# The last feed-forward of a two-layer decoder step: down units interleaved with up units into open PSUM sums

## The chip, the cores and the metric

One Trainium2 chip, eight NeuronCores, one program on all of them; the cores don't talk to each other. Each core computes 64 of the 512 prompt tokens and one of the eight sample sequences. The time is device microseconds of the slowest core.

## The reference, cut to what matters

Two layers (an mLSTM mixer, then sliding-window attention), each followed by a convolutional GLU. The change is in the second of these, the last block of the program:

```python
def conv_glu(h, conv_buf, w_up, conv_w, conv_b, w_down):
    up = h @ w_up
    g, u = up[..., :D_FF], up[..., D_FF:]            # D_FF = 2816
    gp = jnp.concatenate([conv_buf, g], axis=1)
    gc = conv_b
    for j in range(CONV_W):                          # 3 taps over time
        gc = gc + conv_w[j] * gp[:, j:j + T]
    y = (jax.nn.gelu(gc, approximate=False) * u) @ w_down
    return y, gp[:, T:]
...
hp = rmsnorm(xp, norm_ffn[i]); xp = xp + conv_glu(hp, ...)   # the same for the sample group
```

All inputs are fp32, the model is 1024 wide (8 tiles of 128 rows, KD) and the feed-forward 2816 wide (22 tiles, KF).

## The kernel before

**Units.** All weights come as 184 units of 128x1024 fp32 (512 KB), in the order in which TensorE uses them. SyncE loads unit n into one of seven buffers (`stage`) once unit n-7 has been split. ScalarE makes the high fp16 half (line 760), VectorE the low half (line 1027, `lo_ready`), both into one of 27 slots (`wA`, `wB`, `wC`). ScalarE waits until the unit that held the slot before has been used (`unit_used`). TensorE multiplies high by high, high by low and low by high, so a unit is 8 blocks of 128x128 and 24 matmuls (`fm`, line 331). In the last feed-forward each matmul has 76 columns.

**The last feed-forward** has 66 units, 118 to 183: 44 of `up1` (gate tile, u tile, gate tile, and so on, 22 pairs) and then 22 of `down1`. The elementwise chain of pair t is spread over the engines and over iterations: VectorE copies the gate tile out (`gate_in`, line 1261); GpSimd puts the history before it and saves its tail (lines 1519 and 1521); ScalarE applies the first tap (line 900); one iteration later VectorE applies two more taps (line 1265) and ScalarE the GELU (line 906); yet one later VectorE forms the product with the u tile (`product`, line 1253), ScalarE its high half (line 893, `hH`) and GpSimd its low half (line 1512, `hL`). An up tile takes one of seven PSUM banks in a ring (`ring`, `freed`) and gives it back after `gate_in` or `product`.

**The order of the splits** is written into the loops of ScalarE and VectorE. In iteration t they split up to unit 118 + 2t + `up_lead`, VectorE two units behind ScalarE (`LAG`). `up_lead` is 24 - 3t/4, so that most iterations split one unit and every fourth splits two. The rest is split in the loop over the eight down tiles.

**The down tiles** come after all up tiles. Tile m sums 22 blocks over k (2.75 units) in one bank; VectorE scales it into `ytmp` (line 1294) and adds it to the residual `xw` (line 1296), and SyncE stores it (line 1465).

Of the kernel before, what the change touches and what calls it, by code (L numbers as in the profile page):

```python
# [57 lines left out]
        ("kv", 4), ("aq", 8), ("sout", 8), ("up1", 2 * KF), ("down1", KF)]  # L58
SEG0, UNITS = {}, 0
for _name, _count in SEGS:  # L60
    SEG0[_name] = UNITS
    UNITS += _count

# [15 lines left out]
TILES = [("mout", KD), ("up0", 2 * KF), ("down0", KD), ("sout", KD), ("up1", 2 * KF), ("down1", KD)]  # L79
# [5 lines left out]
RES0 = {"mout": 0, "down0": KD, "sout": 2 * KD, "down1": 3 * KD}  # L85

# [19 lines left out]
def build(nc, I, O):  # L106
# [3 lines left out]
    with ctx:  # L110
# [33 lines left out]
        def row(name):  # L144
# [108 lines left out]
            "ac_tr", "ac_in", "k_in", "v_in", "ksq", "qsq", "krs", "qrs", "krss", "qrss",  # L253
# [36 lines left out]
        def tile_end(name, m):  # L290
# [6 lines left out]
            ends = [KF * (i + 1) % 8 != 0 for i in range(KD)]  # L297
            return down_done, sum(ends) * int(name[4:]) + sum(ends[0:m + 1])

        def freed(i):  # L300

            name = [n for n, _ in TILES if TILE0[n] <= i][-1]
            m = i - TILE0[name]
            if not name.startswith("up"):
                return fm_free, RES0[name] + m + 1
            return ff[int(name[2:])][("gate", "h32")[m % 2]], m // 2 + 1

        def up_lead(L, t):


            return 18 + t // 4 if L == 0 else LEAD1 - 3 * t // 4

        def down_lead(L, m):
            return 24 if L == 0 else 8
# [6 lines left out]
        def _(pe):  # L321
# [242 lines left out]
            def ffn(L, cols, q):  # L564
                name = f"up{L}"

                def tile_ready(k):
                    if k >= (5 if L == 0 else 6):
                        norm_sum(q, k)
                    pe.wait_ge(s["z_lo"], 8 * q + k + 1)  # L570

                for t in range(2 * KF):
                    o = ring(TILE0[name] + t)
                    fm(SEG0[name] + t, [o[:, 0:cols]], scaled(cols), k_wait=tile_ready if t == 0 else None)
                name = f"down{L}"
                for m in range(KD):
                    o = ring(TILE0[name] + m)[:, 0:cols]
                    k = 0
                    while k < KF:
# [4 lines left out]
                               k_wait=(lambda k: pe.wait_ge(ff[L]["hL"], k + 1)) if m == 0 else None)  # L584
# [3 lines left out]
                    if L == 0 and m:  # L588
                        norm_sum(1, m - 1)

# [23 lines left out]
            ffn(0, NW, 0)  # L614
# [125 lines left out]
            ffn(1, N1, 2)  # L740

        @block.scalar
        def _(act):
# [143 lines left out]
            def ffn(L, cols, q):  # L887
                up, f = SEG0[f"up{L}"], ff[L]
# [20 lines left out]
                for t in range(KF + 2):  # L909
                    lead = 2 * t + up_lead(L, t)  # L910
                    if t < KF:
                        first_tap(t)
                    if t < KF - 1 or L == 1:
                        splits(up + lead)
# [786 lines left out]
```

## Time and profile before

| | |
|---|---|
| runs | 488.43, 488.67, 509.99 us |
| median | 488.67 us |
| profiled execution, own time | 486.3 us |
| its span (slowest core, 7) | 484.8 us |
| spans of the eight cores | 478.1 to 484.8 us |
| busy: PE, VectorE, ScalarE, GpSimd | 90%, 74%, 61%, 20% |
| last feed-forward on core 7 | from about 402 us to the end |

The profiled execution stands 1.5 us above its span and 2.4 us below the median. Engine rows are of core 7. In a row, the first number is the start, the second the duration in us, then engine, line, operation, written tile and read tiles; brackets hold the idle time of the engine ahead of it and what ended it. "PEclk" is the granted TensorE clock as a share of 2.4 GHz.

### The profile page before, as it was taken

What the parts mean: (1) busy time and instruction counts of PE and PEld (TensorE: products, weight loads), DVE (VectorE), ACT (ScalarE), POOL (GpSimd) and SP (SyncE); (2) the same over time, 40 slices, a digit from 0 to 9 for tenths busy, and PEclk for the clock granted to TensorE, in tenths of its full rate; (3) what the DMA queues carried; (4) which work ended last, traced back from release to release, by engine and by line L of the source; (5) the groups of instructions that cost most, each with busy time, mean ns of one, the idle gap of its engine ahead of it and who ended that gap; (6) DMA issues with size and microseconds to landing.
All of it is one profiled execution on the core that took longest, in us unless ns stands there. A gap on an engine that the chain in (4) does not pass through costs nothing.

```text
span 484.8 us, 13501 instructions; the slowest of 8 cores (478.1 to 484.8 us)
## 1 busy us (share of the span) xinstructions
PE 434.1 (90%) x4795; PEld 366.3 (76%) x4795; DVE 360.0 (74%) x631; ACT 297.7 (61%) x524; POOL 96.3 (20%) x169
## 2 busy tenths in 40 slices
PE   0999999997998899999999999999973798878695
PEld 0789544467966599999999999997542588768595
DVE  1868868038745577799999998778478686999885
ACT  3946551106277457787777786657556477788851
POOL 1130000020000000355454460000100001675400
PEclk9999999988999999999999999999995588998888
DMA  7999954402904374989999978989618566899992
GB/s 189 316 321 314 273 149 127 135 1 74 302 30 122 126 191 152 269 251 272 297 263 269 293 224 273 312 243 254 210 39 276 153 204 184 265 284 295 281 290 49
DMA packets 29945, 103.94 MB, mean 214 GB/s; under 512 B 4469, under 2 KB 4885, under 8 KB 29752
## 3 DMA queue, kind: packets, MB, share of 16 engines
q1 hardware_dynamic: 29384, 101.26, 70.1%
q0 software_dynamic: 496, 1.83, 1.2%
q8 instruction: 39, 0.64, 0.6%
q14 instruction: 26, 0.21, 0.2%
HBM read 101.19 MB, written 2.13 MB: 213 GB/s over the span
## 4 chain that ended last, share of the span: by engine, by line
PE 78%; DVE 7%; issue 7%; ACT 4%; DMA 2%; DVEq 0%; ACTq 0%; SPq 0%; POOL 0%; POOLq 0%
PE PS L331 53%; PE PS L423 9%; DVE wC L1027 2%; PE PS L655 2%; PE PS L628 2%; PE PS L417 2%; DMA C<-in_cols 2%; PE PS L550 1%; PE PS L376 1%; ACT wA L760 1%; PE PS L508 1%; PE PS L510 1%; PE PS L705 1%; PE PS L716 1%; ACT acc L900 1%
## 5 line engine op out<-in xcount | busy, mean ns | idle before, releaser
L1027 DVE SCALAR_TENSOR_TENSOR wA<-stage,wA 128x1024 f16<-128x1024 f32 x80 | 97.2, 1231 | 18.6 <-DMA C<-in_cols 9.7
L760 ACT ACTIVATE wA<-stage 128x1024 f16<-128x1024 f32 x80 | 82.0, 1045 | 24.9 <-DMA stage<-in_w 15.5
L1027 DVE SCALAR_TENSOR_TENSOR wC<-stage,wC 128x1024 f16<-128x1024 f32 x76 | 91.4, 1231 | 0.3 <-ACT wC L760 0.3
L760 ACT ACTIVATE wC<-stage 128x1024 f16<-128x1024 f32 x76 | 77.4, 1045 | 7.4 <-DMA stage<-in_w 5.8
L331 PE MATMUL PS<-zH,wC 128*128 128x76 f16 (+1 forms) x800 | 76.9, 229 | 4.9 <-issue 3.5
L331 PE MATMUL PS<-hnH,wA 128*128 128x206 f16 (+2 forms) x448 | 61.3, 262 | 15.4 <-DVE hnL L1034 11.8
L331 PE MATMUL PS<-zL,wC 128*128 128x76 f16 (+1 forms) x400 | 73.0, 228 | 0.0
L331 PEld LDWEIGHTS PS<-zH,wC 128*128 128x128 f16 x800 | 60.3, 100 | 5.5 <-issue 5.4
L331 PEld LDWEIGHTS PS<-hnH,wA 128*128 128x128 f16 x448 | 41.6, 107 | 20.1 <-issue 16.9
L331 PE MATMUL PS<-hnL,wA 128*128 128x206 f16 (+2 forms) x224 | 48.5, 262 | 0.0
L331 PE MATMUL PS<-zH,wA 128*128 128x206 f16 (+1 forms) x432 | 45.7, 230 | 2.5 <-DVE zL L1240 0.8
L331 PE MATMUL PS<-zL,wA 128*128 128x206 f16 (+1 forms) x216 | 42.1, 229 | 0.0
L760 ACT ACTIVATE wB<-stage 128x1024 f16<-128x1024 f32 x28 | 29.4, 1049 | 19.3 <-PE PS L417 15.3
L331 PEld LDWEIGHTS PS<-zL,wC 128*128 128x128 f16 x400 | 40.4, 101 | 0.0
L1512 POOL TENSOR_TENSOR hL<-h,hH 128x206 f16<-128x206 f32 (+1 forms) x44 | 37.4, 851 | 11.5 <-ACT hH L893 11.3
L331 PE MATMUL PS<-hH,wA 128*128 128x206 f16 (+1 forms) x320 | 33.9, 235 | 4.2 <-POOL hL L1512 2.4
L1519 POOL COPY G<-C 128x2 f32<-128x2 f32 x44 | 15.7, 357 | 108.6 <-DVE G L1261 107.7
L900 ACT ACTIVATE acc<-G,C 128x206 f32<-128x206 f32 (+1 forms) x44 | 22.2, 505 | 24.0 <-POOL G L1519 15.3
L331 PEld LDWEIGHTS PS<-zH,wA 128*128 128x128 f16 x432 | 33.4, 97 | 3.4 <-issue 3.3
L1265 DVE SCALAR_TENSOR_TENSOR acc<-G,C,acc 128x206 f32<-128x206 f32 (+1 forms) x88 | 34.5, 392 | 0.2
L1027 DVE SCALAR_TENSOR_TENSOR wB<-stage,wB 128x1024 f16<-128x1024 f32 x28 | 33.9, 1222 | 0.9 <-ACT wB L760 0.7
L331 PE MATMUL PS<-hH,wC 128*128 128x76 f16 (+1 forms) x304 | 28.9, 228 | 3.1 <-DVE wC L1027 2.9
(311 smaller groups left out, 899.6 us busy)
## 6 DMA issues: line engine op xcount, KB each, us to landing
stage<-in_w SPq DMA_DIRECT2D x184, 512.0 KB, 5.9
xT<-in_x SPq DMA_DIRECT2D x3, 522.0 KB, 11.7
out_mem<-Cnew POOLq DMA_DIRECT2D x1, 1028.0 KB, 6.1
pmS<-in_cols SPq DMA_DIRECT2D x1, 588.0 KB, 14.0
xT<-in_x SPq DMA_DIRECT2D x2, 261.0 KB, 7.6
C<-in_mem SPq DMA_DIRECT2D x1, 514.0 KB, 18.6
C<-in_cols SPq DMA_DIRECT2D x1, 494.5 KB, 12.6
out_y<-xw SPq DMA_DIRECT2D x8, 37.0 KB, 3.2
```

Of the source, the lines that this page charges most:

```text
L331: m = nc.tensor.matmul(o, unit(a, n)[:, 128 * j:128 * (j + 1)], x, start=first and k == ks[0] and i == 0, stop=last and k == ks[-1] and i ...
L376: m = nc.tensor.matmul(o, (gwH, gwL)[a][:, k, :], x, start=k == 0 and i == 0, stop=k == KD - 1 and i == 2)
L417: m = nc.tensor.matmul(PS[0:40, V_BANK[c][tt], :], xs[:, 2 * u + kk, :], unit(a, n)[:, 512 * kk:512 * (kk + 1)], start=u == 0 and kk == 0 ...
L423: m = nc.tensor.matmul(PS[0:c1 - c0, V_BANK[c][tt], :], (hnH, hnL)[b][:, 2 * u + kk, c0:c1], unit(a, n)[:, 512 * kk:512 * (kk + 1)], start ...
L628: m = nc.tensor.matmul(PS[0:cn, tt, :], (zH, zL)[b][:, 2 * u + kk, c0:c0 + cn], unit(a, n)[:, 512 * kk:512 * (kk + 1)], start=u == 0 and k ...
L655: m = nc.tensor.matmul(PS[0:N1, 2 + c, :], (zH, zL)[b][:, 2 * u + kk, Q0:NW], unit(a, n)[:, 512 * kk:512 * (kk + 1)], start=u == 0 and kk ...
L760: nc.scalar.activation(unit(0, n), stage[:, n % STAGE, :], ACT.Copy, scale=WSCALE).then_inc(hi_ready, 1)
L900: nc.scalar.activation(acc[:, t % 3, 0:cols], G[:, t % 2, 2:2 + cols], ACT.Identity, bias=pff[:, t, 10 + L:11 + L], scale=pff[:, t, 4 + 3 ...
L1027: stt(out=unit(1, n), in0=stage[:, n % STAGE, :], scalar=WSCALE, in1=unit(0, n), op0=ALU.mult, op1=ALU.subtract).then_inc(lo_ready, 1)
L1265: stt(out=acc[:, t % 3, 0:cols], in0=G[:, t % 2, j:j + cols], scalar=pff[:, t, 4 + 3 * L + j:5 + 3 * L + j], in1=acc[:, t % 3, 0:cols], op ...
L1512: nc.gpsimd.tensor_tensor(hL[:, t, 0:cols], h32[:, t % 2, 0:cols], hH[:, t, 0:cols], ALU.subtract).then_inc(f["hL"], 1)
L1519: nc.gpsimd.tensor_copy(G[:, b, 2 + prompt:4 + prompt], pff[:, t, 2 * L:2 * L + 2]).then_inc(f["hist"], 1)
```

## The change

The 66 units of the last feed-forward become one list, `LAST`. Behind each pair of up units from pair 11 on, one down unit follows, in the order in which its h tiles come to be, if the last of them is at least four pairs old (`BEHIND`). So 11 down units lie among the up units and 11 behind them. Positions below count in this list: the pair of t=21 has 52 and 53, the down units behind it 54 to 65. The load order (`SOURCE`) follows it.

All eight down sums stay open at once, four side by side in each of two banks. One matmul with a zero operand opens each bank (`down_opened`); GpSimd zeroes `ytmp` for it after the first feed-forward. The up tiles have six banks in place of seven. The blocks of the last two h tiles are multiplied at the very end (`down_ends`). VectorE finishes four tiles with one pair of instructions of 304 columns in place of four pairs of 76, and y is stored in two transfers in place of eight. The splits are spread evenly, about 1.8 per iteration, so that the loop over t splits all units (`split_to`).

```diff
-        ("kv", 4), ("aq", 8), ("sout", 8), ("up1", 2 * KF), ("down1", KF)]
+        ("kv", 4), ("aq", 8), ("sout", 8), ("last", 3 * KF)]
...
+BEHIND = 4
+NEED = [max((8 * _u + _j) % KF for _j in range(8)) for _u in range(KF)]
+DOWN_ORDER = sorted(range(KF), key=lambda _u: NEED[_u])
+WHOLE = sum(_k < KF - 2 for _k in NEED)
+LAST, _n = [], 0
+for _t in range(KF):
+    LAST += [("up", 2 * _t), ("up", 2 * _t + 1)]
+    if NEED[DOWN_ORDER[_n]] <= _t - BEHIND:
+        LAST.append(("down", DOWN_ORDER[_n]))
+        _n += 1
+LAST += [("down", _u) for _u in DOWN_ORDER[_n:]]
...
-            return 18 + t // 4 if L == 0 else LEAD1 - 3 * t // 4
+        def split_to(L, t):
+            if L == 0:
+                return UP[0][2 * t] + 18 + t // 4
+            first = SEG0["last"] + LEAD1
+            return first + (UNITS - 1 - first) * t // (KF + 1)
...
+            def down_opened():
+                none = ytmp[0:1, :, :].rearrange("p a b -> p (a b)")
+                pe.wait_ge(s["none"], 1)
+                pe.wait_ge(s["rs"], 3)
+                pe.wait_ge(fm_free, RES0["sout"] + KD)
+                for m in (0, 4):
+                    nc.tensor.matmul(PS[:, TILE0["sout"] % BANKS if m == 0 else 7, 0:4 * N1], none[:, 0:128],
+                                     none[:, 0:4 * N1], start=True, stop=False, skip_group_check=True)
...
+            def down_ends():
+                units = DOWN_ORDER[WHOLE:]
+                pe.wait_ge(ff[1]["hL"], KF - 2)
+                for u in units:
+                    pe.wait_ge(lo_ready, DOWN1[u] + 1)
+                    down_blocks(u, range(KF - 2))
+                for k in (KF - 2, KF - 1):
+                    pe.wait_ge(ff[1]["hL"], k + 1)
+                    for m in range(KD):
+                        x = down_blocks((KF * m + k) // 8, (k,))
+                        if k == KF - 1 and m in (3, 7):
+                            x.then_inc(down_done, 1)
+            def ffn1():
+                for kind, i in LAST[0:3 * KF - (KF - WHOLE)]:
+                    if kind == "down":
+                        if i == DOWN_ORDER[0]:
+                            down_opened()
+                        pe.wait_ge(lo_ready, DOWN1[i] + 1)
+                        pe.wait_ge(ff[1]["hL"], NEED[i] + 1)
+                        down_blocks(i, range(KF)).then_inc(unit_used, 1)
+                        continue
+                    if i < BANKS - 1:
+                        pe.wait_ge(fm_free, RES0["sout"] + i + 2)
+                    else:
+                        pe.wait_ge(*up_freed(1, i - (BANKS - 1)))
+                    fm(UP[1][i], [PS[:, up_bank(1, i), 0:N1]], scaled(N1), k_wait=tile_ready(2, 6) if i == 0 else None)
+                down_ends()
...
-                        splits(up + lead + 1)
+                        splits(split_to(L, t) + 1)
                     if t >= 2:
                         high(t - 2)
...
+                    for half, done in enumerate(((down_done, DOWN_ENDS + 1),
+                                                 (down_done, DOWN_ENDS + 2))):
+                        ms = slice(4 * half, 4 * half + 4)
+                        dve.wait_ge(*done)
...
+                        nc.vector.tensor_tensor(xw[:, ms, Q0:NW], xw[:, ms, Q0:NW], y1[:, ms, :],
+                                                ALU.add).then_inc(fm_free, 1)
...
-            for m in range(KD):
-                sp.wait_ge(fm_free, RES0["down1"] + m + 1)
-                sp.dma_start(O["y"][:, m, :], xw[:, m, Q0 + GAP:NW]).then_inc(y_out, 16)
+            for half in range(2):
+                ms = slice(4 * half, 4 * half + 4)
+                sp.wait_ge(fm_free, RES0["down1"] + half + 1)
+                sp.dma_start(O["y"][:, ms, :], xw[:, ms, Q0 + GAP:NW]).then_inc(y_out, 16)
...
+            pool.wait_ge(fm_free, RES0["down0"] + KD)
+            nc.gpsimd.memset(ytmp[:, :, :], 0.0).then_inc(s["none"], 1)
             nc.gpsimd.tensor_copy(smask16[:, :], const("smask"))
```

## Rows read from the trace of the kernel before

**Rows 1.** Busy time by stage: bounds, length, PE, PEld, DVE, ACT, POOL, PEclk, DMA share, GB/s.

```profile
260.00:285.00 25.00, 25.00 (x284) 25.00 (x282) 23.27 (x39) 19.02 (x32) 12.95 (x19) 1.00 0.93 277
...
408.00:415.00 7.00, 6.93 (x201) 6.79 (x197) 7.00 (x17) 5.29 (x13) 2.60 (x9) 1.00 0.41 123
415.00:457.00 42.00, 31.50 (x780) 29.84 (x780) 39.78 (x94) 34.80 (x77) 26.06 (x53) 0.96 0.96 288
457.00:476.00 19.00, 14.92 (x348) 14.54 (x348) 16.32 (x23) 11.65 (x13) 1.24 (x3) 0.82 0.88 255
```

**Rows 2.** VectorE in order of time, from the loop over pairs to the end.

```profile
409.62 0.23 DVE L1261 SCALAR_TENSOR_TENSOR G<-PS,rstd 128x76 f32<-128x76 f32 x1
...
413.70 0.23 DVE L1261 SCALAR_TENSOR_TENSOR G<-PS,rstd 128x76 f32<-128x76 f32 x1
...
416.81 0.22 DVE L1261 SCALAR_TENSOR_TENSOR G<-PS,rstd 128x76 f32<-128x76 f32 x1
...
418.75 0.23 DVE L1261 SCALAR_TENSOR_TENSOR G<-PS,rstd 128x76 f32<-128x76 f32 x1
...
474.28 3.49 DVE L1027 SCALAR_TENSOR_TENSOR wC<-stage,wC 128x1024 f16<-128x1024 f32 x3
...
482.62 0.24 DVE L1296 TENSOR_TENSOR xw<-xw,ytmp 128x76 f32<-128x76 f32 x1
```

**Rows 3.** VectorE's splits by line and form, 458.3 to 485 us.

```profile
L1027 DVE SCALAR_TENSOR_TENSOR wC<-stage,wC 128x1024 f16<-128x1024 f32 x11 | 12.8, 1219 | 0.0
L1027 DVE SCALAR_TENSOR_TENSOR wA<-stage,wA 128x1024 f16<-128x1024 f32 x2 | 2.4, 1221 | 0.0
```

**Rows 4.** ScalarE in order of time: one iteration, and its last split.

```profile
415.46 0.45 ACT L900 ACTIVATE acc<-G,C 128x76 f32<-128x76 f32 x1 [1.38 <-DVE h L1253]
...
418.03 0.44 ACT L900 ACTIVATE acc<-G,C 128x76 f32<-128x76 f32 x1
...
475.38 1.06 ACT L760 ACTIVATE wC<-stage 128x1024 f16<-128x1024 f32 x1 [1.44 <-DMA stage<-in_w]
```

**Rows 5.** GpSimd in order of time, beside and between VectorE's splits.

```profile
414.06 1.25 POOL L1519 COPY G<-C 128x2 f32<-128x2 f32 x1 [1.36 <-DVE G L1261]
...
455.40 1.13 POOL L1512 TENSOR_TENSOR hL<-h,hH 128x76 f16<-128x76 f32 x1 [2.46 <-ACT hH L893]
456.81 0.33 POOL L1512 TENSOR_TENSOR hL<-h,hH 128x76 f16<-128x76 f32 x1 [0.28 <-ACT hH L893]
```

**Rows 6.** TensorE's last units in order of time.

```profile
476.24 0.19 PE L331 MATMUL PS<-hH,wC 128*128 128x76 f16 x1 [2.94 <-DVE wC L1027]
...
477.21 0.20 PE L331 MATMUL PS<-hL,wC 128*128 128x76 f16 x1
...
477.50 0.26 PE L331 MATMUL PS<-hL,wC 128*128 128x76 f16 x1
...
477.69 0.26 PE L331 MATMUL PS<-hL,wC 128*128 128x76 f16 x1
...
481.91 0.20 PE L331 MATMUL PS<-hH,wC 128*128 128x76 f16 x1
```

**Rows 7.** Two stretches near the end: columns as in rows 1.

```profile
456.80:463.60 6.80, 5.53 (x86) 5.25 (x85) 4.43 (x8) 4.88 (x6) 1.43 (x3) 0.50 0.92 253
477.30:480.70 3.40, 3.40 (x59) 3.40 (x57) 1.33 (x5) 0.00 (x0) 0.00 (x0) 0.50 0.09 20
```

**Rows 8.** A wide VectorE read of PSUM, and the y stores' time to landing.

```profile
384.38 0.43 DVE L1417 TENSOR_TENSOR hnL<-PS,hnH 128x264 f16<-128x264 f32 x1
...
DMA to landing us min/median/max: 1.5/3.2/5.4
```

**Rows 9.** First feed-forward's end, TensorE's wait for the masks, fp32 matmuls of 264 columns.

```profile
333.45 0.37 DVE L1296 TENSOR_TENSOR xw<-xw,ytmp 128x206 f32<-128x206 f32 x1
...
L662 PEldq EVENT_SEMAPHORE  x1: 51/51/51, 351.9 to 351.9; - x1
...
377.86 2.04 PE L716 MATMUL PS<-PT,ktok 128*64 128x264 f32 x8
```

More of the change, by code:

```diff
@@ L62 @@
     UNITS += _count
+BEHIND = 4
[9 more added lines that the diff above has]
+LAST += [("down", _u) for _u in DOWN_ORDER[_n:]]
+UP = [[SEG0["up0"] + _i for _i in range(2 * KF)],
+      [SEG0["last"] + LAST.index(("up", _i)) for _i in range(2 * KF)]]
+DOWN1 = [SEG0["last"] + LAST.index(("down", _i)) for _i in range(KF)]
+SOURCE = list(range(UNITS))
+for _i in range(2 * KF):
+    SOURCE[UP[1][_i]] = SEG0["last"] + _i
+for _i in range(KF):
+    SOURCE[DOWN1[_i]] = SEG0["last"] + 2 * KF + _i
 FRESH = {n: n for n in range(RING + NXT)}
@@ L85 @@
 RES0 = {"mout": 0, "down0": KD, "sout": 2 * KD, "down1": 3 * KD}
+DOWN_ENDS = sum(KF * (_m + 1) % 8 != 0 for _m in range(KD))
 def offsets(parts):
@@ L296, in tile_end @@
                 return unit_used, SEG0[name] + KF * (m + 1) // 8
-            ends = [KF * (i + 1) % 8 != 0 for i in range(KD)]
-            return down_done, sum(ends) * int(name[4:]) + sum(ends[0:m + 1])
+            return down_done, sum(KF * (i + 1) % 8 != 0 for i in range(m + 1))
         def freed(i):
@@ new lines, in down_blocks @@
+            def down_blocks(u, ks):
+                for j in range(8):
+                    m, k = divmod(8 * u + j, KF)
+                    if k not in ks:
+                        continue
+                    for i, (a, b) in enumerate(THREE):
+                        x = nc.tensor.matmul(down_out(m), unit(a, DOWN1[u])[:, 128 * j:128 * (j + 1)],
+                                             (hH, hL)[b][:, k, 0:N1], start=False, stop=k == KF - 1 and i == 2,
+                                             skip_group_check=True)
+                return x
@@ L913, in ffn @@
                     if t < KF - 1 or L == 1:
-                        splits(up + lead)
+                        splits(split_to(L, t))
                     if 1 <= t <= KF:
@@ L917, in ffn @@
                     if t < KF - 1 or L == 1:
-                        splits(up + lead + 1)
+                        splits(split_to(L, t) + 1)
                     if t >= 2:
                         high(t - 2)
-                for m in range(KD):
-                    splits(SEG0[f"down{L}"] + down_units(m) - 1 + down_lead(L, m))
-                    if L == 0:
+                if L == 0:
+                    for m in range(KD):
+                        splits(SEG0["down0"] + down_units(m) - 1 + 24)
                         norm_tile(1, m)
@@ L1278, in ffn @@
                     if t < KF - 1 or L == 1:
-                        splits(up + lead)
+                        splits(split_to(L, t) - LAG)
                     if t >= 2:
```

90 lines of the change are left out of this document (53 added, 37 removed).

## Prediction

> **What bounds the kernel now.** The cores differ by some 7 us in span, and core 7 is the slowest; all rows are its own. I read the stages of the last feed-forward first [rows 1]. From 408 to 415 us VectorE is busy all the time while the DMA engines stand at a share of 0.41. From 415 to 457 VectorE is at 39.8 of 42 us and the DMA at 0.96. From 457 to 476 VectorE falls to 16.3 of 19, TensorE works at a mixed clock, and ScalarE's last split starts only when its load has landed, at 475.4 [rows 1, 4]. So one stage has three bounds in turn: VectorE, then both, then the loads. The reader should see in [rows 2] why: an iteration with one split lasts 1.94 us (416.81 to 418.75) and one with two 3.11 us (413.70 to 416.81). A split costs more than all of the chain's work in an iteration. In the loop over pairs VectorE splits only what the leads ask for, and 13 splits are left over for the down loop [rows 3]. Since a load goes out only when the split seven units before it is done, a slow start of the splits keeps the DMA idle early and makes the loads late at the end. TensorE has slack: 31.5 of 42 us [rows 1].
>
> The time before from there: last split done at 477.8, last matmul at 482.1, last add at 482.9, span 484.8 [rows 2, 6].
>
> **The splits, by VectorE alone.** At 409.6 the first split of the loop (unit 144) is done and iteration 3 begins [rows 2]. 39 units are left, and 33 loads (units 151 to 183) have still to be issued. Up to there old and new order ask for the same splits. By the new formula, iterations 3 to 21 hold 15 with two splits and 4 with one: 15 x 3.11 + 4 x 1.94 = 54.4 us, to 464.0. Iteration 22 has two and no gate copy, 3.0; iteration 23 has three splits and a product, 3.6. VectorE alone would end its splits at 470.6, against 477.8.
>
> **The loads.** Two splits in 3.11 us ask for a load every 1.55 us. In the stage at share 0.96 the rate was 288 GB/s, which is 1.82 us per load of 512 KB [rows 1]; scaled to a share of 1 it is 1.75. The first feed-forward ran at 277 GB/s, 1.89 us [rows 1]. So the DMA becomes the bound. I take 1.80, nearer to 1.82, because that stage was the same work. 33 loads from 409.6, with 1.5 us for the way of the last (the shortest landing of a store that had the queue to itself [rows 8]): 409.6 + 59.4 + 1.5 = 470.5 for the last landing, against 475.4. ScalarE's 1.06 and VectorE's 1.22 with small gaps follow: last split at 472.9, which is 4.9 us earlier. Bounds from 1.75 to 1.89: 1.7 us earlier to 3.0 later.
>
> **The chain, with two splits in most iterations.** GpSimd's short copy of 128x2 took 1.25 us where a split ran beside it [rows 5], and ScalarE then waited 1.38 us for its first tap [rows 4]. After that its iteration lasted 2.57 us (415.46 to 418.03). It starts 1.76 us behind the gate copy and so ends 4.33 behind it, 1.2 us into a next iteration of 3.11, before the next first tap can begin. So I cost it at nothing; the cover is 0.5 us per iteration, and another 0.5 if the loads stretch the iteration to 3.6.
>
> The Trainium skill, page "SBUF — State Buffer", section "Who interferes with whom", says that VectorE with two SBUF inputs and a GpSimd instruction that reads SBUF exclude each other for the whole instruction. The trace agrees (1.25 us [rows 5]), and it speaks against this change; it is rival D.
>
> **TensorE's end.** This decides how much of the 4.9 us stays. In ScalarE's queue the high half of h tile 19 now stands behind the split of position 62, that of tile 20 behind 64, that of tile 21 behind 65. A late load holds them all, and VectorE's products with them. Position 62 lands three loads before the last, at 465.1. Split 1.06, high half at most 0.45 (a 76-column row [rows 4]), low half 0.33 to 1.13 [rows 5]: h tile 19 is whole at about 467.5. TensorE's queue waits there with position 56, because that unit needs it, and all later units stand behind it. Before that, h tile 17 is there four loads earlier, at 460.3, and positions 54 and 55 are done by 462.0. So TensorE pauses for some 5 us and then has 2 whole units and 8 of which two blocks are held back: 48 + 144 + 48 = 240 matmuls. Full rate is 34.6 ns per matmul (28 matmuls from 476.24 to 477.21), half rate 63 (one block of three from 477.50 to 477.69) [rows 6]. The granted clock fell to 1.2 GHz for 3.4 us soon after the pause of 2.94 us at 476.2, and for 6.8 us around the pauses at 455 to 459 [rows 6, 7]. I take 3.4 us at half rate: 54 matmuls, then 186 x 34.6 ns: 9.8 us, to 477.3. The bounds are 8.3 (all at 2.4 GHz) and 15.1 (all at 1.2). The other wait, for the last split at 472.9 and 66 matmuls behind it, would end at 475.2 and hides under this.
>
> The Trainium skill, page "TensorE: Matmul & The Clock Gate", section "HAM oscillation — how this bites in real kernels", says that bursts of matmuls with waits for data between them start at the half rate again and again. The rows agree for single pauses; it speaks against gathering 240 matmuls behind one pause, and is rival C.
>
> **The finish.** 304 columns cost 0.24 + 228 x (0.43 - 0.24)/188 = 0.47 us an instruction [rows 2, 8]. Before, the last add ended 0.75 us after the last matmul, 0.27 beyond its two instructions. Now a pair costs 0.94 + 0.27 = 1.2; the first starts 12 matmuls ahead of the end, so VectorE ends 1.9 us after TensorE: 1.15 more. From the last add to the span's end it was 1.9 us. The last store has four times the pieces; a store landed in 1.5 us at the least and 3.2 at the median [rows 8], so it adds 0 to 1.7, and I take 0.85.
>
> End: 477.3 + 1.9 + 2.75 = 482.0, against 484.8: **2.8 us less**. Own time 486.3 - 2.8 = 483.5; from the median of the runs, 488.67 - 2.8 = **485.9 us**.
>
> **Costs put at nothing.** The two opening matmuls have 304 fp32 columns. Eight records of 264 columns, two to a matmul, took 2.04 us at half clock [rows 9], so each opening is at most 0.6 us, in a loop where TensorE idles a quarter of the time; without that cover 1.2 us. Six banks in place of seven: TensorE runs ahead until it needs the bank of product t-2, then has three units (2.5 us) per iteration of 3.1 to 3.6; the cover is gone only at half clock (4.5 us). GpSimd now waits for the first feed-forward's residuals (about 334 us) before it zeroes `ytmp` and makes the masks and the negated sinks, and its queued key stores wait with it; TensorE asks for the masks at 351.9 [rows 9], so some 15 us cover it. The store of the convolution tails goes out at about 473 instead of 458 and lands before y even at the longest landing of a y store, 5.4 us [rows 8]. Slots: a split needs the unit 27 positions before it, which TensorE has done long before.
>
> **Rivals.**
> A. *The loads are no faster than they have been.* For it: the share is 0.96 where VectorE was still the bound, and the first feed-forward shows 1.89 us. Against it: share 0.41 and 0.88 at both ends of the stage. 33 x 0.09 = 3.0 later: 488.9, no change.
> B. *The loads reach 1.75 and TensorE doesn't cool.* 485.9 - 1.7 - 1.5 = 482.7, and 481.9 if the store costs nothing more. Against it: the 5 us pause.
> C. *The tail turns into a half-rate burst, slower.* All 240 matmuls at 63 ns: 5.3 us more, 491.2. Each us at half rate loses 0.45, so it ends above the time before once half rate lasts over 3.4 + 2.8/0.45 = 9.6 us; the longest here was 6.8 [rows 7].
> D. *GpSimd's blocked instructions hold the chain, slower.* In an iteration with two splits a copy (1.25) and a low half (1.13 or more) may both be blocked; one more blocked copy per iteration, 0.9 us beyond an open one, exceeds the 0.5 us of cover by 0.4, and 15 times that is 6 us: 491.9. It decides only where the slip is over 0.5 us, and over 1.0 where loads set the pace.
> E. *The change does not do what it says.* Only 11 of 22 down units lie among the up units. If the chain ends one iteration (3.6 us) later, the second half of the down work is as late as before: 489.5.
>
> **How the numbers follow.** Forecast 0.45, A 0.22, B 0.16, C 0.07, D 0.05, E 0.05. The range takes in B below and A, E and the slow end of the forecast above, 482 to 490; what is left out, C, D and a part of the tails, is under 2 in 10. Two per cent, 9.8 us, is about what a measurement of this kernel tells from no change. Below, VectorE's own 470.6, 2.3 us of matmuls and the finish bound the gain at about 7 us. Above, C and D would have to come together. Hence faster 0.03, same 0.93, slower 0.04.
>
> **What would show it.** Last split near 473 with ScalarE waiting for loads from about the middle of the loop on; DMA share above 0.95 from 415 to 470; loads 1.75 to 1.89 us apart; a pause of TensorE of 3 to 6 us near 465, ended by GpSimd's low half, with the clock at half for a while behind it; about 240 matmuls after it; VectorE's last add 1.9 us after the last matmul. I am wrong if ScalarE never waits for a load there (then VectorE is the bound), if TensorE has no pause, or if VectorE idles on GpSimd in the loop.

## The result and the profile after

The kernel became slower: the ratio of the new time to the old is 1.0167, with a 95% interval from 1.0126 to 1.0207. Undisturbed executions took 496.45 and 496.73 us against 488.43 and 488.67; here and below, executions in which the cores of one die showed a lower granted clock are left out. The forecast was 485.9 us, range 482 to 490. The profiled execution took 496.45 us. Its slowest core is core 0 with a span of 494.9 us, where the slowest core before had 484.8.

The stages of core 0 stand first (columns as in [rows 1]).

```profile
415.00:457.00 42.00, 32.03 (x796) 30.11 (x794) 36.28 (x76) 31.30 (x63) 26.92 (x40) 0.96 0.93 288
457.00:476.00 19.00, 12.07 (x288) 11.65 (x288) 14.87 (x26) 12.99 (x25) 6.77 (x14) 0.91 0.80 243
476.00:485.00 9.00, 8.28 (x195) 8.31 (x196) 4.73 (x8) 2.71 (x6) 3.17 (x4) 0.81 0.05 14
485.00:495.00 10.00, 1.75 (x50) 1.61 (x46) 1.81 (x4) 0.00 (x0) 0.00 (x0) 0.82 0.37 30
```

Against [rows 1], VectorE is busy for 36.28 of 42 us from 415 to 457 in place of 39.78, although the change was to give it more to do there. What it waits for is in its list of waits, 405 to 482 us; below it stands the same line of the kernel before (columns: who waited for whom, us in total, times, longest).

```profile
DVE G L1351 <- PE PS L367: 13.1, 8, 2.7
```

```profile
DVE G L1261 <- PE PS L331: 4.4, 4, 2.6
```

The copies of iterations 1 and 2 hold 3.6 us of these waits in either kernel (2.67 and 0.96 after, 2.62 and 0.94 before). So from iteration 3 on VectorE waits for 9.5 us after and 0.8 us before, and all of the 9.5 lie behind 433 us, once down units stand among the up units.

ScalarE's waits of core 0 after, 408 to 480 us, hold no line for a load (on the other cores there is one such wait, of 0.4 us):

```profile
ACT acc L991 <- DVE h L1343: 17.4, 17, 2.7
ACT acc L991 <- POOL G L1624: 1.2, 1, 1.2
ACT acc L997 <- DVE acc L1355: 1.0, 1, 1.0
ACT hH L984 <- DVE h L1343: 0.5, 1, 0.5
```

So VectorE waits for up tiles that it copies into G. VectorE in order of time answers to [rows 2]: first three gate copies at the pace that the change asks for, then two that came late, then the end.

```profile
409.92 0.23 DVE L1351 SCALAR_TENSOR_TENSOR G<-PS,rstd 128x76 f32<-128x76 f32 x1
...
412.90 0.23 DVE L1351 SCALAR_TENSOR_TENSOR G<-PS,rstd 128x76 f32<-128x76 f32 x1
...
415.87 0.23 DVE L1351 SCALAR_TENSOR_TENSOR G<-PS,rstd 128x76 f32<-128x76 f32 x1
...
437.04 0.24 DVE L1351 SCALAR_TENSOR_TENSOR G<-PS,rstd 128x76 f32<-128x76 f32 x1 [2.05 <-PE PS L367]
...
442.00 1.35 DVE L1117 SCALAR_TENSOR_TENSOR wA<-stage,wA 128x1024 f16<-128x1024 f32 x1
445.55 0.24 DVE L1351 SCALAR_TENSOR_TENSOR G<-PS,rstd 128x76 f32<-128x76 f32 x1 [2.20 <-PE PS L367]
...
479.78 1.22 DVE L1117 SCALAR_TENSOR_TENSOR wC<-stage,wC 128x1024 f16<-128x1024 f32 x1
486.43 0.47 DVE L1385 SCALAR_TENSOR_TENSOR acc<-PS,rstd 128x304 f32<-128x304 f32 x1 [5.43 <-PE PS L647]
...
487.97 0.48 DVE L1389 TENSOR_TENSOR xw<-xw,acc 128x304 f32<-128x304 f32 x1
```

A two-split iteration lasts 2.98 us (409.92 to 412.90), a little under the 3.11 of [rows 2]. The stop at 445.55 has its origin in TensorE's order of time, where it stood still inside a down unit, with all that it needs at hand:

```profile
436.00 0.21 PE L367 MATMUL PS<-zH,wA 128*128 128x76 f16 x1 [1.72 <-issue]
...
443.04 0.21 PE L647 MATMUL PS<-hH,wC 128*128 128x76 f16 x1 [2.63 <-issue]
...
460.69 0.24 PE L647 MATMUL PS<-hH,wA 128*128 128x76 f16 x1 [2.03 <-issue]
```

"Issue" means that the profile shows nothing that it waited for. The stretches behind two of these stops show what follows each (columns as in [rows 1]): the mean granted clock is 0.57 and 0.58, so it stands at half for most of the 4 us, while the loads run.

```profile
443.00:447.00 4.00, 3.96 (x70) 3.96 (x71) 1.80 (x6) 2.32 (x7) 0.67 (x3) 0.57 0.99 362
460.00:464.00 4.00, 3.31 (x53) 3.31 (x54) 2.36 (x7) 2.89 (x6) 0.91 (x4) 0.58 0.99 305
```

The DMA queues from 440 to 443 us (packets, MB, share of 16 engines) show what may stand behind the stop at 443.04: transfers of instructions beside the loads.

```profile
q1 hardware_dynamic: 233, 0.84, 90.8%
q8 instruction: 1, 0.02, 2.0%
q14 instruction: 2, 0.02, 1.5%
```

Where the stops stand says more. Number the records of TensorE's queue (matmuls, weight loads and its waits) from the start of the kernel, and take every stop of more than 0.5 us between two matmuls or weight loads from 405 to 480 us on all eight cores. The numbers at which the 43 stops end differ by multiples of 256, without exception; so do those of the 37 stops in the kernel before and of the 18 in half_loads below. Each of the 43 ended 0.9 to 1.6 us (median 1.4) after an instruction transfer of 16,384 bytes had landed. So the stops have fixed places in the program, at starts of blocks of 256 records, and by these times TensorE waited there for its next block of instructions.

At the end TensorE pauses for GpSimd and then works through its burst (answering to [rows 6]):

```profile
476.72 0.19 PE L647 MATMUL PS<-hH,wC 128*128 128x76 f16 x1 [3.72 <-POOL hL L1617]
...
486.55 0.20 PE L647 MATMUL PS<-hH,wC 128*128 128x76 f16 x1
```

The y stores' landing on core 0 answers to the last row of [rows 8]; on the other cores the medians are 3.6 to 5.3 us:

```profile
DMA to landing us min/median/max: 5.9/6.0/6.1
```

Slowest core against slowest core, the 10.1 us come in four parts: the last split at 481.0 against 477.8, +3.2; from there to the last matmul 5.75 against 4.3 us, +1.45; from there to the last add 1.7 against 0.75, +0.95; from the last add to the end of the span 6.45 against 1.9, +4.55.

### The profile page after: what moved, and what is told of

It reads as the page before. It is cut to its first block, busy times and chain, and to the rows that moved or that the text cites. A ratio compares the mean times of both kernels' runs of the same rounds, so it can differ in the third digit from the quotient of the medians.

```text
span 494.9 us, 13453 instructions; the slowest of 8 cores (485.9 to 494.9 us)
## 1 busy us (share of the span) xinstructions
PE 434.7 (88%) x4799; PEld 365.6 (74%) x4799; DVE 358.0 (72%) x619; ACT 296.4 (60%) x524; POOL 105.6 (21%) x170
## 4 chain that ended last, share of the span: by engine, by line
PE 76%; issue 8%; DVE 6%; ACT 6%; DMA 2%; SPq 0%; DVEq 0%; POOL 0%; ACTq 0%; POOLq 0%
PE PS L367 47%; PE PS L459 9%; PE PS L647 3%; DMA stage<-in_w 2%; PE PS L746 2%; PE PS L719 2%; PE PS L453 2%; ACT wA L851 1%; ACT wC L851 1%; PE PS L586 1%; DVE wC L1117 1%; PE PS L412 1%; PE PS L544 1%; PE PS L546 1%; PE PS L796 1%
## 5 line engine op out<-in xcount | busy, mean ns | idle before, releaser
L367 PE MATMUL PS<-zH,wC 128*128 128x206 f16 (+1 forms) x736 | 74.2, 231 | 2.4 <-DVE h L1343 2.2
L367 PE MATMUL PS<-hnH,wA 128*128 128x206 f16 (+2 forms) x448 | 62.0, 262 | 15.0 <-DVE hnL L1124 11.1
L367 PE MATMUL PS<-zL,wC 128*128 128x206 f16 (+1 forms) x368 | 69.9, 230 | 0.0
L367 PEld LDWEIGHTS PS<-zH,wC 128*128 128x128 f16 x736 | 57.0, 101 | 2.9 <-issue 2.9
L367 PE MATMUL PS<-zH,wA 128*128 128x206 f16 (+1 forms) x496 | 51.2, 229 | 7.0 <-issue 3.6
L1624 POOL COPY G<-C 128x2 f32<-128x2 f32 x44 | 26.3, 599 | 121.4 <-DVE G L1351 120.6
L367 PE MATMUL PS<-zL,wA 128*128 128x206 f16 (+1 forms) x248 | 47.2, 229 | 0.0
L367 PEld LDWEIGHTS PS<-zH,wA 128*128 128x128 f16 x496 | 38.4, 100 | 7.9 <-issue 7.8
L367 PEld LDWEIGHTS PS<-zL,wC 128*128 128x128 f16 x368 | 37.3, 101 | 0.0
L1351 DVE SCALAR_TENSOR_TENSOR G<-PS,rstd 128x206 f32<-128x206 f32 (+1 forms) x44 | 13.3, 301 | 21.4 <-PE PS L367 20.4
L1626 POOL COPY convO<-G 128x4 f32<-128x4 f32 x44 | 27.4, 624 | 0.0
## 6 DMA issues: line engine op xcount, KB each, us to landing
xT<-in_x SPq DMA_DIRECT2D x3, 522.0 KB, 11.9
```

What stands on the lines that cost most here:

```text
L367: m = nc.tensor.matmul(o, unit(a, n)[:, 128 * j:128 * (j + 1)], x, start=first and k == ks[0] and i == 0, stop=last and k == ks[-1] and i ...
L1351: stt(out=G[:, t % 2, 2:2 + cols], in0=PS[:, up_bank(L, 2 * t), 0:cols], scalar=1.0 / WSCALE, in1=rstd[:, 0:cols], op0=ALU.mult, op1=ALU.m ...
L1624: nc.gpsimd.tensor_copy(G[:, b, 2 + prompt:4 + prompt], pff[:, t, 2 * L:2 * L + 2]).then_inc(f["hist"], 1)
L1626: nc.gpsimd.tensor_copy(convO[:, L, t, :].rearrange("p (s c) -> p s c", c=2), ends).then_inc(f["tail"], 1)
```

## The experiments

Two suspicions followed. Theory T: TensorE stops while loads run, and now, with three units per iteration, its lead is shorter than a stop, so that VectorE, which used to be covered, waits. Theory Y: the many small pieces of the new stores of y make the tail. Against T stood the ring of six banks by itself (R), the new pace of the splits by itself (P) and the loads as the bound (L).

The table gives medians over the eight cores of one profiled execution of each kernel (for y_packed without cores 2 and 3); the executions come from several chips. The columns are VectorE's wait for TensorE at copies into G, 405 to 482 us; TensorE's stops called issue, 405 to 480 us; the last split; from there to the last matmul; from the last add to the end; the span.

| kernel | G waits | stops | last split | to last matmul | tail | span |
|---|---|---|---|---|---|---|
| before | 3.9 | 8.8 | 477.2 | 2.3 | 1.9 | 484.1 |
| after | 11.2 | 8.7 | 479.4 | 5.8 | 4.9 | 491.6 |
| half_loads | 1.9 | 1.8 | 469.8 | 5.8 | 5.2 | 482.9 |
| before_new_pace | 3.7 | 6.4 | 469.9 | 18.3 | 1.9 | 491.0 |
| before_6_banks | 5.3 | 7.7 | 479.0 | 3.4 | 1.9 | 485.0 |
| gate_first | 9.4 | 8.8 | 476.8 | 5.7 | 5.6 | 489.3 |
| gates_ahead | 4.6 | 7.9 | 473.7 | 4.5 | 5.2 | 485.4 |
| five_in_flight | 7.1 | 6.7 | 480.0 | 5.0 | 4.8 | 492.1 |
| y_packed | 11.2 | 10.1 | 480.4 | 5.8 | 2.2 | 490.0 |
| y_eight_stores | 11.1 | 8.1 | 478.8 | 5.8 | 4.5 | 491.5 |
| ends_in_turn | 11.9 | 9.1 | 479.2 | 2.2 | 4.7 | 489.2 |
| combined | 5.4 | 7.7 | 474.6 | 4.5 | 2.2 | 482.4 |
| combined_open_early | 4.5 | 9.7 | 474.5 | 4.6 | 2.2 | 482.6 |
| combined_six_left | 5.0 | 9.1 | 478.5 | 1.2 | 2.2 | 483.1 |

The reader should see in the first two rows that TensorE stops as long before as after; only who feels it is new.

**half_loads**, half of the bytes of each load from unit 151 on (the other half of such a unit is left as it was, so its results are not those of the reference):

```diff
+                cut = 512 if n >= 151 else 1024
-                sp.dma_start(stage[:, n % STAGE, :], I["w"][SOURCE[n]]).then_inc(staged[n % STAGE], 16)
+                sp.dma_start(stage[:, n % STAGE, 0:cut], I["w"][SOURCE[n]][:, 0:cut]).then_inc(staged[n % STAGE], 16)
```

> The kernel after, but from unit 151 on each load fetches only the first half of the columns (256 KB in place of 512 KB); the other half of such a unit is computed with what an earlier load left there. Nothing else differs, so the three units per iteration, the six banks and the splits are those of the kernel after. Theory T (TensorE stops in the middle of a unit because its next instructions arrive late behind saturated weight loads, and with three units per iteration it has no lead left to hide that from VectorE's gate copy): TensorE's pauses that the profile calls issue fall below 1 us each, VectorE's gate copies wait for TensorE for 3 us at most in 408 to 480 us in place of 10.5, the last split ends at 470 to 474 in place of 481.0, and the span is 6 to 10 us below the 494.9 of the kernel after: a ratio of 0.996 to 1.005 to the kernel before. Rival R (the ring of six banks starves VectorE by itself): the loads don't matter, the waits stay at 8 us or more, ratio 1.015 or above. Rival L (the loads themselves are the bound): ScalarE waited for none in the kernel after, so nothing is gained by this rival either.

Measured: ratio 1.0011 (0.9982 to 1.0039). Slowest core, 415 to 457 us, and its waits:

```profile
415.00:457.00 42.00, 34.44 (x913) 32.69 (x913) 41.47 (x87) 36.32 (x73) 31.73 (x44) 1.00 0.66 171
```

```profile
DVE G L1351 <- PE PS L367: 1.8, 3, 1.2
```

VectorE is busy 41.5 of 42 us and the granted clock is 1.00 in this stretch, with the same six banks and three units per iteration. T holds, R alone does not, and the stops come with the traffic of loads: they stand at the same places of the program and are shorter. Two sizes were missed: single stops reached 1.3 us, and two of the eight cores still waited for 4.6 and 4.8 us.

**before_new_pace**, the pacing alone in the kernel before:

```diff
+            first = SEG0["up1"] + LEAD1
+            return first + (UNITS - 1 - first) * t // (KF + 1)
...
-                    lead = 2 * t + up_lead(L, t)
-                        splits(up + lead)
+                        splits(split_to(L, t))
```

> The kernel before with the new pacing of the splits alone: all of them inside the loop over pairs, 15 iterations with two splits, none left for the down loop. Order of units, seven banks and stores stay. Theory T: TensorE has two units (1.7 us) per iteration of 3 us and keeps its lead, so its pauses stay hidden: VectorE's gate copies wait for 3 us at most, the last split ends at 471 to 475 (477.8 before). But all 22 down units, 18.3 us, stand behind the last up tile at about 465, so the last matmul comes at 483 to 487 (482.1 before): ratio 1.002 to 1.010. Rival P (the pace of two splits per iteration is what makes VectorE late, through the traffic that it asks for): VectorE waits for TensorE for 8 us or more here too, the last split at 478 to 482 and the time at 1.015 or above.

Measured: 494.0 and 495.0 us, where the median before was 486.9 on that chip: 1.016, too few runs for an interval. Its slowest core, VectorE in order of time:

```profile
471.30 1.22 DVE L1033 SCALAR_TENSOR_TENSOR wC<-stage,wC 128x1024 f16<-128x1024 f32 x1
...
491.31 0.24 DVE L1304 TENSOR_TENSOR xw<-xw,ytmp 128x76 f32<-128x76 f32 x1
```

The time is above T's range and would have fitted P, but the profile refutes P: the splits end at a median of 469.9 us, with G waits as before. What is lost is the down work behind the splits, 18.3 us, which ends at 488 and not at the 483 to 487 expected. The pace alone does what the prediction said, if TensorE keeps up.

**before_6_banks**, the ring alone in the kernel before:

```diff
+def bank(i):
+    first = TILE0["up1"]
+    if first <= i < first + 2 * KF:
+        return (first + (i - first) % (BANKS - 1)) % BANKS
+    return i % BANKS
```

> The kernel before with a ring of six banks for the 44 up tiles of the last feed-forward; all else stays. Theory T: the ring by itself takes at most one unit (0.83 us) of TensorE's lead, which two units per iteration refill at once: ratio 0.998 to 1.004, VectorE's waits for TensorE at gate copies at most 2 us more than the 0 to 3.3 us per core before. Rival R (the ring of six is the cause): VectorE waits 5 to 10 us at gate copies, ratio 1.008 to 1.02.

Measured: 1.0048 (1.0015 to 1.0082), G waits of 5.3 us against 3.9. The ring costs something, a little more than T said and less than R; it is not the bulk.

**gate_first**, the down unit one place back:

```diff
-    LAST += [("up", 2 * _t), ("up", 2 * _t + 1)]
-    if NEED[DOWN_ORDER[_n]] <= _t - BEHIND:
+    LAST.append(("up", 2 * _t))
+    if NEED[DOWN_ORDER[_n]] <= _t - 1 - BEHIND:
         LAST.append(("down", DOWN_ORDER[_n]))
         _n += 1
+    LAST.append(("up", 2 * _t + 1))
```

> The kernel after with each down unit moved one place back: behind the next gate tile, in place of ahead of it (order: up tile 2t+1, up tile 2t+2, down unit). Theory T: a gate tile then stands behind one unit (0.83 us) and not two after the bank wait, so each of the 7 waits of VectorE for a gate tile shrinks by up to 0.83 us: 10.5 us become 5 to 6, the last split comes at 475 to 477 and the time falls by 4 to 6 us: ratio 1.004 to 1.009 in place of 1.0167. Rival R (the ring alone sets the lead): the gate tile waits for the same bank at the same time as before, no gain: 1.014 or above. Rival P (traffic makes VectorE late, not TensorE's order): no gain either.

Measured: 1.0195 (1.0120 to 1.0271), no gain. The median core won 2.6 us in its last split, but the two slowest waited as long as ever (12.1 us in the slowest) and had longer tails, and the slowest core is the time. T had expected the waits to halve, so this size was a miss of T. A likely reason, not tested by itself, is that one unit of lead more (0.83 us) is less than a stop and the half clock behind it.

```profile
DVE G L1352 <- PE PS L368: 12.1, 9, 2.4
```

**gates_ahead**, a lead of two iterations with the same banks:

```diff
-    LAST += [("up", 2 * _t), ("up", 2 * _t + 1)]
+    LAST += [("up", 2 * _g) for _g in (range(AHEAD + 1) if _t == 0 else (_t + AHEAD,)) if _g < KF]
+    LAST.append(("up", 2 * _t + 1))
...
-            return (TILE0["sout"] + 1 + i % (BANKS - 1)) % BANKS
+            turn = (0, 1, 2, 4)[i // 2 % 4] if i % 2 == 0 else (3, 5)[i // 2 % 2]
+            return (TILE0["sout"] + 1 + turn) % BANKS
```

> The kernel after with TensorE's order and banks rearranged, same six banks and three units per iteration: gate tiles run two iterations ahead of their up halves (order: gate tile t+2, up half t, down unit, gate tile t+3), four banks for gate tiles, two for up halves. A gate tile then follows the wait for product t-2 by 2.5 us and is needed 2.5 iterations (7.4 us) later: 4.9 us of lead in place of about 2.0, more than the longest pause of TensorE seen (2.9 us). Theory T (TensorE's pauses reach VectorE because its lead is shorter than they are): VectorE waits for TensorE at gate copies for 3 us at most per core in 405 to 482 us (median 11 in the kernel after), the last split ends at 469 to 474 (median 479 in the kernel after, 470.0 in the kernel before with the new pace), the time is 6 to 10 us under the kernel after: ratio 0.996 to 1.004. Rival P (the traffic makes VectorE or the splits late in another way): waits and last split stay, ratio 1.014 or above.

Measured: 489.7 and 493.6 us beside a single run before of 488.4, so no interval; their mean is above the expected ratio. By the profile the mechanism is the one of T: TensorE stops as before (7.9 us), and VectorE's waits fall from 11.2 to 4.6 us, the last split from 479.4 to 473.7. The 4.6 us are more than the 3 us expected, and the slowest core still waited for 6.2 us. Its longest wait, 2.7 us, ended at 463.25, behind two stops of 1.87 and 1.97 us (to 454.67 and to 462.63) with a mean granted clock of 0.72 between them; that such losses add up to more than 4.9 us of lead is argued and not shown by a run:

```profile
DVE G L1355 <- PE PS L370: 6.2, 5, 2.7
```

**five_in_flight**, two loads fewer in the queues:

```diff
-                    sp.wait_ge(lo_ready, n - STAGE + 1)
+                    sp.wait_ge(lo_ready, n - (STAGE if n < 151 else 5) + 1)
```

> The kernel after, but from unit 151 on a load goes out only when the split five (in place of seven) units before it is done: two loads fewer stand in the queues. Theory Q (TensorE's instructions come late because their transfer stands behind the loads already queued): its pauses shrink by about a third, VectorE's waits at gate copies fall from a median of 11 us to 5 to 8, the last split to 475 to 478: ratio 1.004 to 1.012. Rival S (the pauses depend on the DMA engines being busy at all, not on the depth of the queue): no change, 1.014 to 1.02. Rival L (loads then come too late): ScalarE waits for loads in the loop, last split after 481, ratio over 1.02.

Measured: one run, 498.3 against 488.4 us. Both Q and L show: stops of 6.7 in place of 8.7 us and G waits of 7.1, but on core 5 ScalarE now waited for loads, and the last split did not move. Inconclusive on how the stops depend on the depth of the queue.

```profile
ACT wC L851 <- DMA stage<-in_w: 6.1, 5, 1.8
ACT wB L851 <- DMA stage<-in_w: 2.4, 2, 1.5
```

**y_packed**, y written to a packed tile before it is stored:

```diff
-                        nc.vector.tensor_tensor(xw[:, ms, Q0:NW], xw[:, ms, Q0:NW], y1[:, ms, :],
+                        nc.vector.tensor_tensor(y_pack(half), xw[:, ms, Q0 + GAP:NW], y1[:, ms, GAP:N1],
                                                 ALU.add).then_inc(fm_free, 1)
...
-                sp.dma_start(O["y"][:, ms, :], xw[:, ms, Q0 + GAP:NW]).then_inc(y_out, 16)
+                sp.dma_start(O["y"][:, ms, :], y_pack(half)).then_inc(y_out, 16)
```

> The kernel after, but the last additions write y into a packed tile, so that each of the two stores reads 1,184 contiguous bytes per partition (128 pieces) in place of four times 296 bytes (512 pieces). Theory Y1 (the number of small pieces makes the tail): from VectorE's last add to the end of the span it takes 2 to 3 us in place of 4.5 to 6.5, so the time falls by 2 to 4 us: ratio 1.008 to 1.013. Rival Y2 (a store behind another store lands late by itself, or the bytes do it): the tail stays at 4 us or more and the ratio at 1.0167.

Measured: one run, 491.2 us beside 488.4, a ratio of 1.006, lower than Y1 had it. The tail is 2.1 to 2.2 us on all six cores. The stores of core 4 (count, KB each, us from issue to landing):

```profile
out_y<-h SPq DMA_DIRECT2D x1, 148.0 KB, 1.9
out_y<-ytmp SPq DMA_DIRECT2D x1, 148.0 KB, 1.8
```

**y_eight_stores**, y in eight stores of 128 pieces:

```diff
-                sp.dma_start(O["y"][:, ms, :], xw[:, ms, Q0 + GAP:NW]).then_inc(y_out, 16)
+            for m in range(KD):
+                sp.wait_ge(fm_free, RES0["down1"] + m // 4 + 1)
+                sp.dma_start(O["y"][:, m, :], xw[:, m, Q0 + GAP:NW]).then_inc(y_out, 16)
```

> The kernel after with y in eight stores of 128 pieces (four issued after each half) in place of two of 512 pieces; bytes and pieces are the same. Theory Y1 (pieces): tail of 4 us or more from the last add, ratio 1.014 to 1.02. Rival Y3 (it is the size of one store: its pieces are handled one behind another): tail 2 to 3.5 us, ratio 1.008 to 1.013.

The slowest core's eight issues (ns of one, first and last start) and their landing:

```profile
L1569 SPq DMA_DIRECT2D out_y<-xw x8: 343/383/385, 489.5 to 492.8; - x8
...
DMA to landing us min/median/max: 1.5/1.7/1.9
```

Measured: 496.2 us, tail 4.5. The time is Y1's, but the reason is not: on this core each store of 128 pieces lands in 1.7 us at the median, as Y3 had it (six cores have medians of 1.6 to 1.7, the other two 2.3 and 3.2), and the eight issues stand in a row of 3.3 us (489.5 to 492.8), so that the last one starts 2.4 us behind the last add. The same bytes take 6.0 us as two stores of 512 pieces on core 0 after (3.6 to 5.3 on its other cores) and 1.8 on every core as two of 128 long ones. The Trainium skill, page "DMA: Bandwidth & Descriptors", section "Why small descriptors are slow (HBM only)", puts the overhead of a 256-byte descriptor at 27%. That alone would not turn 1.8 us into 3.6 or more; and the same pieces of 296 bytes land fast in stores of 128, so here the pieces per store made the tail. The measurement decides.

**ends_in_turn**, the down units that are left taken as h tiles and splits come, with the blocks of the last four h tiles held back:

```diff
-                pe.wait_ge(ff[1]["hL"], KF - 2)
-                for u in units:
-                    pe.wait_ge(lo_ready, DOWN1[u] + 1)
-                    down_blocks(u, range(KF - 2))
+                for k, new in zip(range(KF - HELD, KF + 1), (units[:-5], units[-5:-3], units[-3:-2], units[-2:-1],
+                                                             units[-1:])):
+                    for u in new:
+                        pe.wait_ge(lo_ready, DOWN1[u] + 1)
+                        x = down_blocks(u, range(k))
...
+                    pe.wait_ge(ff[1]["hL"], k + 1)
+                    for u in sorted(begun):
+                        x = down_blocks(u, (k,))
```

> The kernel after with the last ten down units taken in the order in which h tiles and splits become ready, and nothing else. The waits of the loop and the store of y stay, so the last split stays at a median of 479 and the tail behind the last add at 4 us or more. If the burst of 240 matmuls behind h tile 19 sets the last matmul, that comes 1 to 3 us after the last split in place of 5.8 and the time falls by 3 to 5 us: ratio 1.006 to 1.012. If the last split or a cold TensorE sets it, it stays 5 us behind: ratio 1.0167.

Measured: 1.0095 (1.0059 to 1.0132). The last matmul comes 2.2 us after the last split in place of 5.8: the burst was on the path.

**combined**, gates_ahead, y_packed and ends_in_turn together:

> The kernel after with three edits together: gate tiles two iterations ahead (as in the run of that name), y packed, and the last ten down units taken in the order in which h tiles and splits become ready, the blocks of the last four h tiles held back, in place of one wait for h tile 19 and 240 matmuls behind it. From the single runs: last split at a median of 473.7; then the last unit's 24 matmuls and what waits for h tile 21, 45 matmuls in all, 1.6 us at 2.4 GHz and 2.8 at 1.2, so the last matmul 1 to 3 us after the last split in place of 5.8; last add 1.7 us after that or less, since the first half of y is finished earlier; end 2.2 us later. Median span by core 473.7 + 2 + 1.5 + 2.2 = 479.4, slowest core some 3 us above: a time of 481 to 486, ratio 0.985 to 0.995 to the kernel before. If the burst behind h tile 19 was not what set the end (rival: the last split and the clock do), the last matmul stays 4 us or more behind the last split: ratio 0.992 to 1.0.

Measured: 0.9984 (0.9962 to 1.0007). The last matmul stays 4.5 us behind the last split, the rival's result, and the ratio lies in the rival's range; yet on core 4 TensorE waited for nothing from 465 us to the end, so it was late by itself. All three edits together still bring the time back only to that of the kernel before.

**combined_open_early**, the same with the opening moved:

```diff
-                        if i == DOWN_ORDER[0]:
-                            down_opened()
...
+                    if i == 3:
+                        down_opened()
```

> As the run called combined, but the two banks of sums are opened (two matmuls of zeros over 304 fp32 columns) behind the fourth up tile, where TensorE waits for banks anyway, and not in front of the first down unit, in the stretch where VectorE waits for TensorE. The opening took 2.4 us at half clock in one core's profile of the run with gate tiles ahead. If that counts, VectorE's waits at gate copies fall by another 1 to 2 us and the time by as much: ratio 0.002 to 0.004 below that of combined. If the opening is covered, as the prediction had it, no difference (within 0.002).

Measured: 0.9965 (0.9942 to 0.9988), 0.0019 under combined with intervals that overlap: the opening isn't shown to cost anything, nor to be free.

**combined_six_left**, six splits left for behind the loop:

```diff
-            return first + (UNITS - 1 - first) * t // (KF + 1)
+            return first + (UNITS - 1 - LEFT - first) * t // (KF + 1)
```

> As combined_open_early, but the loop over pairs splits six units fewer (a slower pace in every iteration) and the six follow behind the loop. In combined and combined_open_early the last matmul came 4.5 us behind the last split although TensorE had nothing to wait for there: its down work starts only when h tiles exist, and it is behind by the end. With six splits fewer in the loop, iterations are shorter, h tiles come up to 7 us earlier, and the down units start as much earlier. If TensorE's late start of the down units is what is left, the last matmul comes 1 to 2.5 us behind the last split and the time falls by 2 to 3 us: ratio 0.989 to 0.993. Rival: the first loads then go out later again, as in the kernel before, and ScalarE waits for loads at the end; the last split comes 2 us later or more, and the ratio is 0.996 to 1.002.

Measured: 0.9941 (0.9918 to 0.9964), faster than the kernel before by 0.6%, and by the two ratios 2.2% faster than the kernel after (0.9941 / 1.0167 = 0.978); its interval overlaps that of combined_open_early, so which of the two is better isn't shown. The ratio lies between the two ranges that were expected, and both sides had a part: the last matmul comes 1.2 us behind the last split, so TensorE's late start was what was left in combined; and the last split comes 4 us later, with ScalarE waiting for loads at the end again, as before. Core 4, the slowest, VectorE in order of time:

```profile
479.61 1.22 DVE L1136 SCALAR_TENSOR_TENSOR wC<-stage,wC 128x1024 f16<-128x1024 f32 x1 [0.96 <-ACT wC L868]
...
482.66 0.47 DVE L1409 TENSOR_TENSOR ytmp<-xw,acc 128x296 f32<-128x296 f32 x1
```

## Why the prediction was wrong

The forecast span was 482.0 and the measured one 494.9, 12.9 us more. By its own terms: last split +8.1 (472.9 forecast, 481.0 measured), from there to the last matmul +1.35 (4.4 and 5.75), to the last add -0.2 (1.9 and 1.7), to the end +3.7 (2.75 and 6.45).

**The step that failed is "Six banks in place of seven", put at nothing**, with the sentence on TensorE's slack on which it rests. It took TensorE to need a steady 2.5 us for three units in an iteration of 3.1 to 3.6, and saw the cover gone only at half clock. That condition came true behind stops (0.57 and 0.58 for 4 us after two of them), and the prediction gave no chance to it in the loop. A share of 31.5 of 42 us [rows 1] says nothing on how the idle time is spread. TensorE stood still for a median of 8.8 us per core, in single stops of up to 3.3, already before. That could be read in the trace of before, and the prediction did not list it; core 7's line, 405 to 480 us, is

```profile
PE PS L331 <- issue: 6.0, 5, 2.1
```

The cover is not the idle share but the lead: with a gate tile behind an up half and a down unit, it is some 2.0 us by the estimate put down ahead of gates_ahead, and that is shorter than many of these stops. What had been put at nothing cost 9.5 us of waits on core 0.

**The splits, by VectorE alone**: right as far as it goes. Its 470.6 is met by half_loads (469.8) and before_new_pace (469.9). On core 0 after, the copy of iteration 3 starts 0.3 us later than in [rows 2], and VectorE waits for 9.5 us of TensorE from there on: 470.6 + 0.3 + 9.5 = 480.4, against 481.0.

**The loads**: wrong. ScalarE waited for none of them in the loop, in the kernel after. With VectorE stopped, the loads were asked for more slowly than they could come; and in before_new_pace, where it wasn't stopped, ScalarE's waits for loads came to 1.7 us on the slowest core. So 1.80 us per load was not a bound that set the splits. The prediction had named this as a sign of being wrong (ScalarE never waits for a load), with VectorE as the bound in that case; the bound was TensorE's stops.

**The chain**: right. Two-split iterations lasted 2.98 us, and VectorE had no line of waits for GpSimd's copies; rival D did not happen.

**TensorE's end**: right in mechanism and nearly in size. A pause ended by GpSimd's low half (3.72 us) and 10.0 us for 240 matmuls to the last (9.8 forecast), with the clock at half from 477.7 to 481.1, the 3.4 us that the sum had taken; but from 476.7 and not from 467.5, since h tile 19 hangs on the late copies. The burst was counted as unavoidable and is not (ends_in_turn).

**The finish**: 1.7 us to the last add against 1.9, right. The store was mis-sized: 0 to 1.7 us were allowed for four times the pieces, and the tail grew by 4.55. The bound was the median of stores of 128 pieces [rows 8]; four times as many pieces in a store were outside what those rows can bound.

**The openings**, put at nothing: 1.2 us for both at half clock was too low. They took 1.29 us together on core 0, at full clock, and 2.39 us at half clock on core 4 of gates_ahead; combined_open_early leaves open whether that cost time.

**Rivals**: C and D alone forecast a kernel that is slower by more than 1 us (491.2 and 491.9), and neither mechanism was seen: the burst did not run at half clock as a whole (10.0 us for 240 matmuls), and VectorE did not wait for GpSimd. E had the consequence, a late chain that makes the down work late (h tile 19 came some 9 us late), without this cause. None of the five held what happened.

**What stays open**: why a block of instructions came late. The places of the stops and the transfers ahead of their ends show that TensorE waited for instructions, and halving the loads' bytes took the stops from 8.7 to 1.8 us; five_in_flight doesn't show how the depth of the queue bears on it, and a kernel with fewer instructions for TensorE at the same traffic was not tried. The Trainium skill, page "Runtime: NRT & Kernel Launch", section "Instruction fetch mechanics", says that engines stream their instructions in blocks of 16 KiB through a DMA queue of their own, and that crossing a block is mostly hidden. The trace agrees on the size (16,384 bytes for 256 records) and not on the hiding: of 88 block starts from 405 to 480 us on the eight cores after, 43 were stops of more than 0.5 us, at a DMA share of 0.93 (core 0, 415 to 457 us), and the longest of those shown took 2.63 us.

## What to carry to other kernels

Before an engine with idle time is given more work per iteration, list its longest single stops in the trace, those called issue among them, and compare them with its lead in us (from the wait that frees its buffer to the moment that its consumer needs the result); a share of busy time tells neither. Here the stops stood at fixed places of the instruction stream, so that they can be found by counting. If the lead is too short, order the units so that what is needed soonest is computed iterations ahead, and give that kind of tile more of the buffers. A last store is on the path with its whole landing time: gather its pieces into long contiguous ones with the instruction that writes them anyway.

## What the runs showed of the hardware that was not expected

- TensorE stopped inside a unit with nothing to wait for, 1.7 to 2.6 us each in the rows shown, 8.7 us per core in 75 us at the median; with half the bytes per load 1.8 us. All of the stops over 0.5 us (43 after, 37 before, 18 in half_loads) stood a multiple of 256 records of its queue apart, and ended 0.9 to 1.6 us behind the landing of 16,384 bytes of instructions (after).
- Two stores of 148 KB to y landed after 6.0 us on the slowest core (medians of 3.6 to 5.3 on the others) in 512 pieces of 296 bytes each, and after 1.8 us on all cores in 128 pieces of 1,184 bytes; a store of 37 KB in 128 pieces of 296 bytes landed in 1.6 to 1.7 at the median on six cores, in 2.3 and 3.2 on two.
- SyncE issued eight stores within 3.3 us, 0.47 us apart, so that dividing a store in four costs its last part 1.4 us of issue.
